# The first three u tiles of the input projection, in quarters between the adaLN blocks

## The chip, the cores and the metric

The kernel runs on the eight cores of one Trainium2 chip, each with its own part of the sequence, without exchange between them. The time is that of the slowest core, in microseconds of the device. The engines of a core are TensorE (PE, its weight loads PEld), VectorE (DVE), ScalarE (ACT), GpSimd (POOL) and SyncE (SP); the last two issue most of the transfers.

## The reference

One layer of a decoder: an adaptive LayerNorm, one input projection for attention and a state space model (SSM) side by side, an output projection, and a feed-forward block. What matters here is its beginning:

```python
mod = (jax.nn.silu(c) @ w_ada + b_ada)            # 2048 x 12288
shift1, scale1, gate1, shift2, scale2, gate2 = ...
h    = _layer_norm(x) * (1 + scale1) + shift1      # 520 rows on each core
proj = h @ w_in                                    # q, k, v, f_logit, u
...
x  = LN1(alpha * x + (1 + gate1) * mix)            # gate1 to gate2 are wanted later
h2 = LN0(x) * (1 + scale2) + shift2
x  = LN2(alpha * x + (1 + gate2) * W_down relu(W_up h2)^2)
```

All is float32. The projections are made of three products of a split into a high and a low part each (`hi*hi + lo*hi + hi*lo`), so each weight slot is converted on ScalarE (the high part) and subtracted on VectorE (the low part, called its split below) before TensorE can use it.

## The kernel before, in words

**The adaLN stage.** The weights of the first 4096 columns of `w_ada` (shift1 and scale1) come as 64 loads of 0.5 MB, issued by POOL into a ring of 11 buffers. TensorE takes them in order, two for each step of a loop over `n = 0, 2, ..., 62`; "block n" is the step that takes loads n and n+1. Eight loads make a group of 512 columns (`m = n // 8`): ScalarE copies the group's bank (`ada_part`), TensorE sums it over partition groups (`ada_sum(m - 1)`, at `n % 8 == 4`), VectorE adds the bias (`ada_bias`). The order of the groups is such that after groups 2j and 2j+1 the rows k = 4j to 4j+3 of h (128 columns of the model each, 16 in all) can be modulated: `modulate(j)` on VectorE and `modulate_high(j)` on ScalarE.

**The input projection.** Its columns are tiles of 128: eight of u (c = 0 to 7), one of the forget gate, eight of k, then q and v. A tile is two weight slots of 0.5 MB (`s` = 0, 1), each for eight of the 16 rows k, six matmuls for one k (two halves of the 520 rows, three products). The weights are loaded by SP in order of slots; up to slot 33 they have two raw buffers only, so slot g + 2 is asked for when the split of slot g is done (`RAW_BEFORE`). The split parts have three buffers: slot g + 3 is converted when the matmuls of slot g are done (`w_used`).

**Between the two.** The first three u tiles (`EARLY = 3`) have their first slots as slots 0, 1, 2 and their second as 3, 4, 5. The first ones run within the adaLN stage, whole (8 k), after blocks 40, 46 and 52; the second ones follow the stage. From slot 3 on the remaining 128 loads of `w_ada` (for the gates and the second modulation) are spread among the matmuls (`ADA_AT`, in `between(g, k8)`): two blocks in slots 3, 4, 5, 6, somewhat fewer later. They have a ring of four buffers only.

Each engine works its list strictly in the order written out in the program. Other work of the stage: the turning of x on TensorE (`turn_rows`, `keep_rows`), the offsets of the cached pages' decay (`offs`, a matmul after block 28 into bank 7, then `page_decay` on VectorE, and a store by POOL, `dk_st`), and the SSM's input matrix (`gain_spread`, after block 36, into banks 6 and 7, then `ssm_in_matrix` on VectorE, which tile 2 waits for, since it uses the same banks). The buffers `lfr` and `pre` of the page decay lie over the low parts of slots 0 and 1.

Of the kernel before, what the change touches and what calls it, by code (L numbers as in the profile page):

```python
# [34 lines left out]
H = 8  # L35
# [3 lines left out]
PAGE = 128  # L39
PAGES = PAST // PAGE  # L40
# [23 lines left out]
EARLY = 3  # L64
# [19 lines left out]
ADA1 = 8  # L84
ADA2 = len(ADA_ORDER) - ADA1
CPAD = 2 * ADA2 - 2
EARLY_AT = [40, 46, 52]

EXPS = [1, 2, 3, 4, 5, 6, 7, 8, 16, 32, 64]

# [24 lines left out]
NRAW, NW = 3, 3  # L115
# [62 lines left out]
def program(nc, a, o):  # L178
    with ExitStack() as ctx:
        base, end = 16512, 229368  # L180

        def at(name, shape, off, dt=F32):
            n = 4
            for s in shape[1:]:
                n *= s
            assert off % 4 == 0 and base + off + n <= end, (name, off, n)
            return nc.alloc_sbuf_tensor_at(name, shape, dt, offset=base + off)
# [3 lines left out]
        def S(name):  # L191
            if name not in sems:
                sems[name] = ctx.enter_context(nc.semaphore(name))
            return sems[name]
# [16 lines left out]
        later = cons[0:PAGES, 192:208]  # L211
# [81 lines left out]
        braw = at("braw", [P, 2, 8, NST], R0 + 43008)  # L293
        gsp = at("gsp", [P, 2, GP, 2, GC], R0 + 47104)
        gtmp = [at(f"gtmp{i}", [P, 8, NST], R0 + 55296 + 2048 * i) for i in range(2)]
        lfr = at("lfr", [PAGES, H, PAGE], W0 + 4096 * (NRAW + NW))
        pre = at("pre", [PAGES, H, PAGE], W0 + 4096 * (NRAW + NW + 1))

        kT = at("kT", [P, H, NR_], R0)
        uT = at("uT", [P, 8, NR_], R0 + 16640)  # L300
# [102 lines left out]

        def w_low(e, g):
            e.wait_ge(S("w_hi"), g + 1)
            if g == 0:
                e.wait_ge(S("dk_st"), 16)
            nc.vector.tensor_tensor(wlo[W_SLOT[g]][:, :], raw[RAW_SLOT[g]][:, :], whi[W_SLOT[g]][:, :].bitcast(F32),  # L408
                                    ALU.subtract).then_inc(S("w_lo"), 1)
# [210 lines left out]
        def gain_spread(e):  # L620

            e.wait_ge(S("gain"), 1)
            e.wait_ge(S("D_pre"), 1)
            for i in range(2):
                for k in range(8):
                    mm = nc.tensor.matmul(ps[6 + i][:, k * NST:k * NST + NST],
                                          gsp[:, i, 4 * k:4 * k + 4, :, :].rearrange("p g r c -> p (g r c)"), nsel,
                                          start=True, stop=True)
            mm.then_inc(S("gain_t"), 1)
# [48 lines left out]
        def page_decay(e, own):  # L678

            e.wait_ge(S("offs"), 1)  # L680
            own(V.tensor_copy(offs[:, :], ps[7][0:PAGES, 0:H]))
            V.tensor_tensor(pre[:, :, :], offs[:, :].unsqueeze(2).to_broadcast([PAGES, H, PAGE]), pre[:, :, :],
                            ALU.subtract).then_inc(S("D_pre"), 1)

# [9 lines left out]

            return 6 if c == 2 else 2 * (c % 2)

        def proj_mm(e, c, s, between):

            b, g = proj_bank(c), tile_slot(c, s)
            if s == 0 and c > 2:  # L700
                e.wait_ge(S("pj_ev"), c - 1)
            if s == 0 and c == 2:
                e.wait_ge(S("Bb"), 2)
            if s == 0 and c in VT_[0:2]:
                e.wait_ge(S("q_row"), c - VT_[0] + 1)
            w_ready(e, g)
            for k8 in range(8):
                k = 8 * s + k8
                if c == 0:
                    e.wait_ge(S("m_lo"), k + 1)  # L710
                hw, lw = whi[W_SLOT[g]][:, k8 * P:k8 * P + P], wlo[W_SLOT[g]][:, k8 * P:k8 * P + P]
                for x, w in ((xhi, hw), (xlo, hw), (xhi, lw)):
                    st, en = x is xhi and w is hw and k == 0, w is lw and k == KC - 1
                    nc.tensor.matmul(ps[b][:, 0:HALF[0]], w, x[:, k, 0:HALF[0]], start=st, stop=en)  # L714
                    mm = nc.tensor.matmul(ps[b + 1][:, 0:HALF[1]], w, x[:, k, HALF[0]:], start=st, stop=en)  # L715
                if k8 == 7:
                    mm.then_inc(S("w_used"), 1)
                between(g, k8)

        def proj_src(c):  # L720
            b = proj_bank(c)
# [953 lines left out]
        def _(e):  # L1675
# [12 lines left out]
                keep_rows(e, t)  # L1688
            ada_part(e, 2)
            modulate_high(e, 0)  # L1690
            ada_part(e, 3)
            modulate_high(e, 1)
            w_high(e, 0)
            ada_part(e, 4)
            w_high(e, 1)
            w_high(e, 2)
            ada_part(e, 5)
            modulate_high(e, 2)
            ada_part(e, 6)
            w_high(e, EARLY)  # L1700
            ada_part(e, 7)
            modulate_high(e, 3)
            for g in range(EARLY + 1, 2 * EARLY):
                w_high(e, g)
            for n in range(NB3):
                b_rows(e, n)

# [85 lines left out]
        @block.tensor  # L1793
        def _(e):
            e.wait_ge(S("cons_in"), 16)
            e.wait_ge(S("silu"), 1)

            def between(g, k8):

                if g in PAIRS and k8 in (3, 7)[:len(PAIRS[g])]:  # L1800
                    ssm_in(e, PAIRS[g][k8 // 4])
                for h in range(H - 1):
                    if (g, k8) == (tile_slot(VT_[h + 1], 1), 3):
                        v_turn(e, h)
                if (g, k8) == (tile_slot(VT_[0], 0), 3):
                    q_turn(e, 1)
                for i in range(4):
                    if (g, k8) == (P_AT + i, 2):
                        p_scores(e, i)
                    if (g, k8) == (P_AT + 1 + i, 0):  # L1810
                        p_turn(e, i)
                for i in range(3):
                    if (g, k8) == (PV_AT[i], 6):
                        p_values(e, i)
                if (g, k8) == (P_AT + 4, 4):
                    d_new(e)
                if (g, k8) == (Q1 + 10, 1):
                    ada_sum(e, ADA1)
                if (g, k8) in PAGE_AT:
                    d_scores(e, PAGE_AT[g, k8])  # L1820
                if (g, k8) in ADA_AT:
                    ada_mm(e, 8 * ADA1 + 2 * ADA_AT.index((g, k8)))
            turned = 0
            for n in range(0, 8 * ADA1, 2):
                ada_mm(e, n)
                if n % 8 == 4 and n >= 8:
                    ada_sum(e, n // 8 - 1)
                if n in (10, 12, 16, 18, 20):
                    turn_rows(e, turned)
                    turned += 1  # L1830
                if n == 28:
                    e.wait_ge(S("totl"), 1)
                    nc.tensor.matmul(ps[7][0:PAGES, 0:H], later, totl[:, :], start=True, stop=True).then_inc(
                        S("offs"), 1)
                if n == 36:
                    gain_spread(e)
                if n in EARLY_AT:
                    proj_mm(e, EARLY_AT.index(n), 0, between)
            ada_sum(e, ADA1 - 1)
            for c, half in TILES[EARLY:]:  # L1840
                proj_mm(e, c, half, between)
            q_mm(e, 0)
            q_mm(e, 1)
            for c in VT_:
                for half in range(2):
                    proj_mm(e, c, half, between)
            v_turn(e, H - 1)
            ssm_y(e)
            v_sample(e)
            p_values(e, 3)  # L1850
            d_turn(e, 0)
            glu_mm(e, 0)
            p_rows_turn(e)
            glu_mm(e, 1)
            d_turn(e, 1)
            d_turn(e, 2)
            d_turn(e, 3)
            wo_mm(e, 0, range(1))
            d_turn(e, 4)
            wo_mm(e, 0, range(1, 8))  # L1860
            d_values(e, range(PAGES + 1))
            wo_mm(e, 0, range(8, 11))
            d_rows_turn(e)
            wo_mm(e, 0, range(11, 16))
            wo_mm(e, 1, range(16))
            x1_scales(e)
            h2_turn(e)
            for kind, f in BLOCKS:
                if kind == "up":
                    up_mm(e, f)  # L1870
                else:
                    down_mm(e, f)
            y_scales(e)

        @block.vector
        def _(e):
# [12 lines left out]
            ssm_gain(e, own)  # L1889
            ada_bias(e, 1)  # L1890
            modulate(e, 0)
            ada_bias(e, 2)
            page_decay(e, own)
            ada_bias(e, 3)
            modulate(e, 1)
            w_low(e, 0)
            w_low(e, 1)
            ssm_in_matrix(e, own)
            w_low(e, 2)
            page_index(e, own)  # L1900
            ada_bias(e, 4)
            ada_bias(e, 5)
            modulate(e, 2)
            ada_bias(e, 6)
            w_low(e, EARLY)
            ada_bias(e, 7)
            modulate(e, 3)
            for g in range(EARLY + 1, 2 * EARLY):
                w_low(e, g)
            for s in range(EARLY, WS0 + 1):  # L1910
                if s + 2 >= 2 * EARLY:
                    w_low(e, s + 2)
# [187 lines left out]
```

## Time and profile before

| | |
|---|---|
| Three runs, median (lowest to highest) | 1139.47 us (1114.63 to 1197.03) |
| Profiled execution, its own time | 1111.45 us |
| Span of its slowest core (core 4); of all cores | 1109.5 us; 1089.6 to 1109.5 us |
| TensorE busy | 1007.3 us (91%) |
| VectorE, ScalarE, GpSimd busy | 817.0, 591.4, 152.2 us |
| Transfers | 314.17 MB, mean 283 GB/s |
| Mean granted clock of TensorE, core 4 | 0.952 |

The rows are of core 4. A busy TensorE is not one at its peak: its matmuls are pipelined, and the granted clock has two levels, 2.4 GHz (1.00) and 1.2 GHz (0.50). An engine's idle time costs only where that engine, or who waits for it, is on the chain that ends last.

### The profile page before, as it was taken

Reading aid. Unit: us, or ns where it says so; the run is one execution under the profiler, and the core shown is the slowest. Engines: PE = TensorE matmul, PEld = TensorE weight load, DVE = VectorE, ACT = ScalarE, POOL = GpSimd, SP = SyncE. Lnnn points to the kernel's source line nnn. Section 1 sums busy time; section 2 is a strip of 40 time slices with the busy share of each in tenths; the row PEclk is TensorE's granted clock in tenths of the full one; section 3 lists DMA queues with packets and bytes.
Section 4 is the critical chain, followed back from the end, with each engine's and each line's share of the span. In section 5 each row is a group of like instructions: output and inputs, shape, how many; then the busy total and the mean of one; then the engine's idle time right before and its main releaser. Section 6 shows DMA issues by size and latency. Waiting matters only on the chain.

```text
span 1109.5 us, 16344 instructions; the slowest of 8 cores (1089.6 to 1109.5 us)
## 1 busy us (share of the span) xinstructions
PE 1007.3 (91%) x6333; PEld 670.4 (60%) x6333; DVE 817.0 (74%) x1376; ACT 591.4 (53%) x843; POOL 152.2 (14%) x254
## 2 busy tenths in 40 slices
PE   1679989999899999999997879999999999999998
PEld 0236667777677777777885545355555555555553
DVE  7375384879698687794672529888888888888888
ACT  1132154757487564423222627167777777777773
POOL 3241212212122210111334120000000000000000
PEclk9975979999999999999998989699999999999998
DMA  8999978898778886855566979999999999999992
GB/s 274 341 324 326 293 237 256 265 294 257 245 266 268 285 281 221 282 176 174 214 219 212 318 243 293 338 329 327 344 327 336 326 338 335 331 335 329 332 339 100
DMA packets 88076, 314.17 MB, mean 283 GB/s; under 512 B 12008, under 2 KB 12472, under 8 KB 87152
## 3 DMA queue, kind: packets, MB, share of 16 engines
q1 hardware_dynamic: 54112, 191.61, 52.3%
q0 software_dynamic: 33568, 121.27, 33.3%
q8 instruction: 50, 0.82, 0.3%
q10 hardware_dynamic: 320, 0.26, 0.1%
q14 instruction: 26, 0.21, 0.1%
HBM read 311.72 MB, written 1.38 MB: 282 GB/s over the span
## 4 chain that ended last, share of the span: by engine, by line
PE 60%; DMA 22%; DVE 10%; ACT 3%; issue 3%; POOL 1%; SPq 0%; POOLq 0%; ACTq 0%; DVEq 0%
DMA adr<-ada 14%; PE psb L714 9%; PE psb L1345 9%; PE psb L715 8%; PE psb L1347 8%; PE psb L1346 8%; PE psb L436 7%; DVE wlo L408 4%; DMA rawx<-wst 3%; DMA raw<-wst 3%; ACT whi L402 2%; DMA rawn<-wst 2%; DMA pg<-cv,idx 1%; PE psb L1411 1%; PE psb L915 1%
## 5 line engine op out<-in xcount | busy, mean ns | idle before, releaser
L436 PE MATMUL psb<-adr,scT 128*32 128x512 f32 x768 | 114.5, 678 | 61.5 <-DMA adr<-ada 56.3
L421 POOL DMA_DIRECT2D adr<-ada x192 | 104.1, 547 | 399.2 <-PE psb L436 354.5
L408 DVE TENSOR_TENSOR wlo<-raw,whi 128x1024 fp32r<-128x1024 f32 x95 | 115.0, 1222 | 49.9 <-ACT whi L402 48.9
L408 DVE TENSOR_TENSOR wlo<-rawx,whi 128x1024 fp32r<-128x1024 f32 x100 | 118.7, 1222 | 13.4 <-ACT whi L402 12.8
L402 ACT ACTIVATE whi<-raw 128x1024 fp32r<-128x1024 f32 x95 | 99.5, 1059 | 54.3 <-PE psb L715 30.3
L714 PE MATMUL psb<-xhi,whi 128*128 128x256 f32 x400 | 125.7, 314 | 3.1 <-DVE wlo L408 3.1
L714 PEld LDWEIGHTS psb<-xhi,whi 128*128 128x128 f32 x400 | 76.7, 192 | 69.3 <-issue 63.7
L402 ACT ACTIVATE whi<-rawx 128x1024 fp32r<-128x1024 f32 x100 | 103.2, 1058 | 25.1 <-PE psb L1347 16.6
L715 PE MATMUL psb<-xlo,whi 128*128 128x264 f32 x400 | 115.4, 288 | 0.0
L715 PE MATMUL psb<-xhi,whi 128*128 128x264 f32 x400 | 115.1, 288 | 0.0
L715 PE MATMUL psb<-xhi,wlo 128*128 128x264 f32 x400 | 114.8, 287 | 0.0
L714 PE MATMUL psb<-xhi,wlo 128*128 128x256 f32 x400 | 113.9, 285 | 0.0
L714 PE MATMUL psb<-xlo,whi 128*128 128x256 f32 x400 | 113.8, 284 | 0.0
L1345 PE MATMUL psb<-whi,hhi 128*72 128x512 f32 x256 | 102.6, 401 | 3.6 <-DVE wlo L408 3.5
L1345 PE MATMUL psb<-whi,rhi 128*72 128x512 f32 x256 | 103.7, 405 | 2.3 <-DVE wlo L408 0.3
L1347 PE MATMUL psb<-wlo,hhi 128*72 128x512 f32 x256 | 101.9, 398 | 0.0
L1346 PE MATMUL psb<-whi,hlo 128*72 128x512 f32 x256 | 101.6, 397 | 0.0
L1347 PE MATMUL psb<-wlo,rhi 128*72 128x512 f32 x256 | 100.7, 393 | 0.0
L1346 PE MATMUL psb<-whi,rlo 128*72 128x512 f32 x256 | 100.7, 393 | 0.0
L408 DVE TENSOR_TENSOR wlo<-rawr,whi 128x1024 fp32r<-128x1024 f32 x68 | 81.1, 1222 | 13.7 <-ACT whi L402 13.6
L402 ACT ACTIVATE whi<-rawr 128x1024 fp32r<-128x1024 f32 x68 | 70.1, 1056 | 38.6 <-PE psb L1347 34.0
L715 PEld LDWEIGHTS psb<-xhi,whi 128*128 128x128 f32 x400 | 77.1, 193 | 0.0
(322 smaller groups left out, 1898.3 us busy)
## 6 DMA issues: line engine op xcount, KB each, us to landing
adr<-ada POOLq DMA_DIRECT2D x192, 512.0 KB, 13.6
rawx<-wst SPq DMA_DIRECT2D x100, 512.0 KB, 18.3
raw<-wst SPq DMA_DIRECT2D x95, 512.0 KB
rawr<-wst SPq DMA_DIRECT2D x68, 512.0 KB, 18.5
rawp<-wst SPq DMA_DIRECT2D x38, 512.0 KB, 19.0
rawm<-wst SPq DMA_DIRECT2D x24, 512.0 KB, 18.7
rawn<-wst SPq DMA_DIRECT2D x22, 512.0 KB, 18.8
xrow<-x SPq DMA_DIRECT2D x4, 1024.0 KB, 15.7
```

Of the source, the lines that this page charges most:

```text
L402: nc.scalar.activation(whi[W_SLOT[g]][:, :], raw[RAW_SLOT[g]][:, :], ACT.Copy).then_inc(S("w_hi"), 1)
L408: nc.vector.tensor_tensor(wlo[W_SLOT[g]][:, :], raw[RAW_SLOT[g]][:, :], whi[W_SLOT[g]][:, :].bitcast(F32), ALU.subtract).then_inc(S("w_lo" ...
L421: e.dma_start(adr[ADA_SLOT[n]][:, :, :].rearrange("p k n -> p (k n)"), a["ada"][n]).then_inc(S(f"adr{ADA_SLOT[n]}"), 16)
L436: mm = nc.tensor.matmul(ps[4][32 * j:32 * j + 32, :], scT[:, k, c0:c0 + 32], adr[ADA_SLOT[n + j // 2]][:, j % 2, :], start=k < 4 and m <= ...
L714: nc.tensor.matmul(ps[b][:, 0:HALF[0]], w, x[:, k, 0:HALF[0]], start=st, stop=en)
L715: mm = nc.tensor.matmul(ps[b + 1][:, 0:HALF[1]], w, x[:, k, HALF[0]:], start=st, stop=en)
L915: nc.tensor.matmul(ps[6 + i], B3[n % NB3][:, i, :], u3[n % 2][:, 0:SEQ], start=True, stop=True)
L1345: nc.tensor.matmul(acc, hi[:, k, :], hw, start=first, stop=False)
L1346: nc.tensor.matmul(acc, lo[:, k, :], hw, start=False, stop=False)
L1347: return nc.tensor.matmul(acc, hi[:, k, :], lw, start=False, stop=last)
L1411: return nc.tensor.matmul(ps[bank][0:OWN, :], pick[32 * i:32 * i + 2, :], rt[32 * i:32 * i + 2, n * CW:n * CW + CW], start=True, stop=True)
```

## The change

The first three u tiles are cut into quarters of four k. Three rounds of three quarters run within the adaLN stage, after blocks 32, 34, 36 (k 0 to 3), 40, 46, 52 (k 4 to 7) and 54, 58, 60 (k 8 to 11); the last quarters (k 12 to 15) stay behind the stage. There the adaLN blocks that were spread over eight k of slots 3, 4, 5 stand before the four that are left: two places for each k.

For this the modulation needs its splits earlier. The page offsets move from block 28 to 22 and from bank 7 to bank 0, the scale spread (`gain_spread`) from block 36 to 26, and the page decay's buffers to the low parts of slots 1 and 2. On VectorE and ScalarE the splits of slots 0, 1, 2 move to between groups 2 and 3 (in front of modulation 1, around the input matrix), and those of slots 3, 4, 5 in front of modulation 3. The order of the loads in both queues is the same.

```diff
-EARLY_AT = [40, 46, 52]
+EARLY_AT = [[32, 34, 36], [40, 46, 52], [54, 58, 60]]
...
-        lfr = at("lfr", [PAGES, H, PAGE], W0 + 4096 * (NRAW + NW))
-        pre = at("pre", [PAGES, H, PAGE], W0 + 4096 * (NRAW + NW + 1))
+        lfr = at("lfr", [PAGES, H, PAGE], W0 + 4096 * (NRAW + NW + 1))
+        pre = at("pre", [PAGES, H, PAGE], W0 + 4096 * (NRAW + NW + 2))
...
         def w_low(e, g):
-            if g == 0:
+            if g == 2:
                 e.wait_ge(S("dk_st"), 16)
...
         def gain_spread(e):
             e.wait_ge(S("gain"), 1)
-            e.wait_ge(S("D_pre"), 1)
...
-            own(V.tensor_copy(offs[:, :], ps[7][0:PAGES, 0:H]))
+            own(V.tensor_copy(offs[:, :], ps[0][0:PAGES, 0:H]))
...
-        def proj_mm(e, c, s, between):
+        def proj_mm(e, c, s, between, part=range(8)):
...
+            late = s == 1 and c < EARLY
+            if s == 0 and c == 0 and part[0] == 0:
+                e.wait_ge(S("D_pre"), 1)
-            if s == 0 and c == 2:
+            if s == 0 and c == 2 and part[0] == 0:
                 e.wait_ge(S("Bb"), 2)
-            for k8 in range(8):
+            for k8 in part:
                 k = 8 * s + k8
+                if late and k8 >= 4:
+                    between(g, 2 * k8 - 8)
+                    between(g, 2 * k8 - 7)
...
-                between(g, k8)
+                if not late:
+                    between(g, k8)
...
# ScalarE
             modulate_high(e, 0)
+            w_high(e, 0)
             ada_part(e, 3)
-            modulate_high(e, 1)
-            w_high(e, 0)
-            ada_part(e, 4)
             w_high(e, 1)
             w_high(e, 2)
+            modulate_high(e, 1)
+            ada_part(e, 4)
             ada_part(e, 5)
             modulate_high(e, 2)
+            w_high(e, EARLY)
+            w_high(e, EARLY + 1)
             ada_part(e, 6)
-            w_high(e, EARLY)
+            w_high(e, EARLY + 2)
             ada_part(e, 7)
             modulate_high(e, 3)
-            for g in range(EARLY + 1, 2 * EARLY):
-                w_high(e, g)
...
# TensorE
-                if n == 28:
+                if n == 22:
                     e.wait_ge(S("totl"), 1)
-                    nc.tensor.matmul(ps[7][0:PAGES, 0:H], later, totl[:, :], start=True, stop=True).then_inc(
+                    e.wait_ge(S("x_val"), 17)
+                    nc.tensor.matmul(ps[0][0:PAGES, 0:H], later, totl[:, :], start=True, stop=True).then_inc(
                         S("offs"), 1)
-                if n == 36:
+                if n == 26:
                     gain_spread(e)
-                if n in EARLY_AT:
-                    proj_mm(e, EARLY_AT.index(n), 0, between)
+                for q in range(3):
+                    if n in EARLY_AT[q]:
+                        s, k8 = divmod(4 * q, 8)
+                        proj_mm(e, EARLY_AT[q].index(n), s, between, range(k8, k8 + 4))
             ada_sum(e, ADA1 - 1)
             for c, half in TILES[EARLY:]:
-                proj_mm(e, c, half, between)
+                proj_mm(e, c, half, between, range(4, 8) if c < EARLY else range(8))
...
# VectorE
             modulate(e, 0)
+            page_decay(e, own)
+            w_low(e, 0)
             ada_bias(e, 2)
-            page_decay(e, own)
-            ada_bias(e, 3)
-            modulate(e, 1)
-            w_low(e, 0)
             w_low(e, 1)
             ssm_in_matrix(e, own)
             w_low(e, 2)
+            ada_bias(e, 3)
+            modulate(e, 1)
             page_index(e, own)
             ada_bias(e, 4)
             ada_bias(e, 5)
             modulate(e, 2)
+            w_low(e, EARLY)
+            w_low(e, EARLY + 1)
             ada_bias(e, 6)
-            w_low(e, EARLY)
+            w_low(e, EARLY + 2)
             ada_bias(e, 7)
             modulate(e, 3)
-            for g in range(EARLY + 1, 2 * EARLY):
-                w_low(e, g)
```

## Rows read from the trace of the kernel before

**Rows 1.** Stages: length; PE, PEld, DVE, ACT, POOL busy; clock; transfer share; GB/s.

```profile
0.00:138.50 138.50, 91.21 (x578) 53.26 (x579) 73.32 (x192) 28.68 (x49) 41.74 (x76) 0.87 0.96 312
138.50:176.00 37.50, 31.97 (x214) 23.37 (x215) 24.79 (x102) 16.47 (x27) 6.30 (x12) 0.85 0.79 243
176.00:430.00 254.00, 242.37 (x1857) 191.14 (x1858) 197.87 (x447) 165.12 (x319) 50.51 (x96) 0.99 0.81 266
...
700.00:1109.00 409.00, 399.66 (x1661) 226.63 (x1659) 349.83 (x337) 276.61 (x295) 0.00 (x0) 0.96 0.96 318
```

**Rows 2.** TensorE in time, 72 to 139 us: start, duration, work, idle before.

```profile
72.01 4.13 PE L436 MATMUL psb<-adr,scT 128*32 128x512 f32 x24 [0.72 <-ACT gpart L449]
...
83.34 1.94 PE L436 MATMUL psb<-adr,scT 128*32 128x512 f32 x8 [2.87 <-DMA adr<-ada]
...
90.01 7.07 PE L626 MATMUL psb<-cons,gsp 128*128 128x64 f32 x32
...
113.10 0.38 PE L714 MATMUL psb<-xhi,whi 128*128 128x256 f32 x1
...
119.08 2.78 PE L436 MATMUL psb<-adr,scT 128*32 128x512 f32 x24
121.79 1.05 PE L458 MATMUL psb<-cons,gpart 128*128 128x2 f32 x8
...
136.82 1.87 PE L458 MATMUL psb<-cons,gpart 128*128 128x2 f32 x8 [0.71 <-ACT gpart L449]
138.54 0.56 PE L714 MATMUL psb<-xhi,whi 128*128 128x256 f32 x1
```

**Rows 3.** Two windows of five microseconds, columns as in group 1.

```profile
90.00:95.00 5.00, 5.00 (x25) 5.00 (x25) 4.71 (x13) 3.50 (x5) 0.00 (x0) 0.50 1.00 346
...
110.00:115.00 5.00, 5.00 (x43) 3.16 (x36) 2.96 (x6) 0.60 (x1) 3.14 (x6) 1.00 0.65 193
```

**Rows 4.** POOL in order of time, adaLN loads 53 to 56.

```profile
110.66 2.09 POOL L421 DMA_DIRECT2D adr<-ada  x4 [7.38 <-PE psb L436]
```

**Rows 5.** The chain that ended last, behind the stage.

```profile
147.39 0.28 issue
...
148.19 9.68 DMA adr<-ada
...
220.75 7.29 DMA adr<-ada
```

**Rows 6.** TensorE in order of time, the seventh late adaLN block.

```profile
174.87 1.07 PE L436 MATMUL psb<-adr,scT 128*32 128x512 f32 x8 [2.08 <-DMA adr<-ada]
```

**Rows 7.** VectorE in order of time: gains, page decay, splits, input matrix, modulation 2.

```profile
68.22 1.67 DVE L616 TENSOR_SCALAR gsp<-prm,cons 128x512 f32<-128x512 f32 x4
...
77.48 1.21 DVE L682 TENSOR_TENSOR pre<-offs,pre 16x1024 f32<-16x1024 f32 x1
...
95.51 1.22 DVE L408 TENSOR_TENSOR wlo<-raw,whi 128x1024 fp32r<-128x1024 f32 x1
...
101.73 0.68 DVE L638 TENSOR_TENSOR gtmp<-psb,braw 128x512 f32<-128x512 f32 x1
...
108.92 2.29 DVE L648 TENSOR_TENSOR Blo<-Bb,Bhi 128x2048 fp32r<-128x2048 f32 x1
...
123.16 2.70 DVE L539 TENSOR_SCALAR xv<-xv,modT 128x512 f32<-128x512 f32 x8
125.76 2.53 DVE L544 TENSOR_TENSOR xlo<-xv,xhi 128x520 fp32r<-128x520 f32 x4
```

**Rows 8.** Transfers issued up to 150 us: KB each, median us to landing.

```profile
adr<-ada POOLq DMA_DIRECT2D x72, 512.0 KB, 13.6
...
dk_d<-pre POOLq DMA_DIRECT2D x1, 64.0 KB, 10.5
```

**Rows 9.** SP's queue: the load of slot 2.

```profile
96.76 0.33 SPq L393 DMA_DIRECT2D raw<-wst  x1
```

**Rows 10.** ScalarE in order of time: the conversion of slot 2.

```profile
105.28 1.06 ACT L402 ACTIVATE whi<-raw 128x1024 fp32r<-128x1024 f32 x1 [4.72 <-DMA raw<-wst]
```

## The prediction

> **What bounds the kernel now.** I read the busy time by stage first [rows 1]. The last column group is to be read as a pair: which of TensorE and the transfers is near its limit. In the adaLN stage, up to 138.5 us, the transfers run at a share of 0.96 and TensorE is busy for 91 of 138.5 us; up to about 86 us it waits for adaLN blocks (a row says "DMA adr<-ada" in brackets) [rows 2]. From 176 us to the end the relation turns: TensorE is busy for 242 of 254 us in the projections and for 400 of 409 in the feed-forward. So work that leaves the later stage for idle TensorE time of the first is worth its length, if that time is idle, and if the later stage does not wait for something else.
>
> The second look, at TensorE in order of time [rows 2], says that from about 86 us the idle time is gone: the scale spread (90.01, 7.07 us), two times six microseconds of u tile and the adaLN blocks follow each other to 138.54 with gaps under 1 us. The third, the five-microsecond windows [rows 3], shows why the transfers nevertheless have holes there: at 110 to 115 us their share is 0.65, and POOL, which issues adaLN loads, had waited 7.38 us for TensorE to give a buffer back [rows 4]: 11 buffers are in the ring, a u tile holds up their release. Between 90 and 95 us the granted clock is 0.50, the 1.2 GHz level, though TensorE is busy all the time.
>
> After 138.5 us the ring has only four buffers, so a pair of blocks is asked for when the pair two places earlier has been used. The chain of waits passes through these loads again and again: 9.68 us at 148, 7.29 at 221 [rows 5]. From the end of the last adaLN sum (138.54) to the seventh of the second set of blocks (174.87, after a 2.08 us wait for its load) pass 36.3 us [rows 2, 6], in which TensorE is busy for 32 of 37.5 at a clock of 0.85 [rows 1].
>
> **The change, part by part. The tiles.** 48 matmuls of half a u tile run from 113.10 to 119.08, 6.0 us [rows 2], so a quarter is 3.0 us. Before, three halves (18.0) lie in the stage and three behind it; after, nine quarters (27.0) lie in it and three (9.0) behind. 9.0 us is thus moved, and 9.0 is the most that the move itself can bring. Nothing is removed.
>
> **Early parts that cost nothing.** The page offsets move to block 22 and bank 0 and wait for the last kept rows; behind them stands block 24, which waits until 72.01 for its bank anyway [rows 2], so nothing is lost. The scale spread moves from block 36 to 26, at about 74.7; the products it needs end at 69.9 [rows 7], and its wait for the page decay goes to the first quarter. It takes 7.07 us at 0.50 clock [rows 2, 3], half of that at full clock; which it gets can't be read, I take 5.0 and keep 3.5 and 7.1 for the range. It now stands where TensorE waits for loads a little later (2.87 us at 83.34, and two shorter ones), which covers most of it. The store of the decay must land before split 2 now, no longer before split 0: 10.5 us after 78.7 [rows 7, 8], so by 90, ahead of the 95 below.
>
> **The first round of quarters.** With the spread done at 79.7, blocks 28 and 30 and a sum (1.05 us each at full clock, [rows 2]), the bank copy of 0.7 and block 32 end at 84.8. Tile 0: to 87.8; block 34: 88.9; tile 1: 91.9; block 36 and a sum: 94.0. Tile 2 needs split 2. VectorE does split 1 (1.2 us, as [rows 7] at 95.51) at about 84, then the whole input matrix, 101.73 to 111.21, 9.5 us, then split 2: 95.9. Its weight load is asked for when split 0 is done (80 instead of 96.76 [rows 9]) and needs 8.5 us by the one row that shows such a wait (asked 96.76, converted from 105.28 [rows 9, 10]), so 89: hidden by the input matrix. TensorE loses 1.9 us here. Behind split 2 stand modulation 1 on VectorE (5.2 us [rows 7]) and, on ScalarE, its high parts and the copy of block group 4; tile 2 ends at 98.9, block 38 at 100.0, group 4's copy costs 0.7.
>
> **The second round.** Block 40 ends at 101.7, tile 0 at 104.7, blocks 42 to 46 with a sum at 108.9, tile 1 at 111.9, blocks 48 and 50 at 114.0. Block 52 needs load 53. Loads 34 and 35 were there at 83.3 [rows 2]; from there 18 adaLN blocks and the weights of slots 2, 3 and 4, all asked for earlier than now, are 21 times 0.524 MB, at 340 GB/s [rows 3] 1.54 us each: 115.7. So the block is done at 116.8 and the sum at 117.9. Before, this sum ends at 122.8 [rows 2]. 4.9 us are gained here, because no whole half tile holds up the ring.
>
> **The third round** gives that back. Modulation 2 starts from that sum and ends at 123.5; split 3 at 124.8. Only now can slot 5 be asked for, since the weights have two raw buffers: 125.1, landed at 133.5 with the 8.5 us of above, converted and split (1.05 and 1.22) at 135.9. TensorE: tile 2's second quarter to 120.9, block 54 to 122.0, a wait for split 3 to 124.8, tile 0 to 127.8, blocks 56 and 58, tile 1 to 132.9, block 60 and its sum to 135.0. Tile 2 runs from 135.9 to 138.9, block 62 to 140.0, copy 0.7, last sum, which took 1.87 us at the lower clock [rows 2], to 142.2. Before this point was 138.54: the stage ends **3.7 us later**, with 9.0 us more work in it. The bounds: 139.0 if neither load holds TensorE up (it reaches block 52 at 114.0 and tile 2's third quarter at 135.0, 1.7 and 0.9 sooner, and the last sum has the full clock), 147.3 with a load of slot 5 as long as the adaLN ones, 13.6 [rows 8]. A first round at half clock first eats the 1.7 us before block 52.
>
> The Trainium skill, DMA: Bandwidth & Descriptors, section on queues, rings and completion order, says that each DMA engine takes turns between the queue rows that have work, a packet from each. By that a weight load would land after twice its own bytes, an estimate of 3.1 us; the trace has 8.5. By the rule tile 2 would start at 135.0 instead of 135.9, when TensorE gets there, and the total would be 0.9 us less. I go by the row.
>
> **Behind the stage.** The three late quarters have all six adaLN places of the old halves, so only 1.5 us of matmuls lie between two blocks. The first late block starts at once (before, 12 matmuls came first), the tile then waits for modulation 3, some 3.7 us after the sum. From here the four-buffer ring sets the pace, not TensorE: a pair's cycle is the block (1.05), the way to POOL and the issue (0.28 [rows 5], and 2.09 for four, [rows 4], so 0.52), and the landing, 7.29 to 9.68 [rows 5]. I take 8.0, nearer the lower, since slots 6 and 7 are asked for before the stage ends and no longer stand beside these loads: with the release 10.0 us. Blocks 1, 3, 5, 7 are three cycles: 30.0 us from the end of the stage (27.4 to 34.6) in place of 36.3, a gain of **6.3 us**, not 9.0. What else could be late there is split 6, which stands behind the powers of the state matrix on VectorE; TensorE does not wait for it now, and needs it some 26 us after the stage's end.
>
> **The sum:** 36.3 - 30.0 - 3.7 = 2.6 us sooner at the seventh late block. From there TensorE's order and work are the same and it is busy 95% and more [rows 1], so the shift stays. The profiled execution took 1111.45 us for a span of 1109.5; 1111.45 - 2.6 = 1108.9, **1109 us**. The three runs shown lie between 1114.63 and 1197.03 with a median of 1139.47, 28.0 above the profiled execution; nothing in the program says which of these a new run resembles, so I forecast one like the profiled one and let the upper end of the range reach to a median like the one shown.
>
> **Rivals.** *The whole 9.0.* The stage ends at 138.5 as before, since the 4.9 us of the second round are kept (slot 5's load lands early and the clock is full), and the ring lands in 7.3: 36.3 - 3 x 9.1 = 9.0, so 1102.5. For it: the holes of the transfers at 110 to 115. Against it: TensorE has 9.0 us more to do in a stretch without gaps.
> *Slower, by slot 5's weights.* Its load stands beside a full adaLN queue, and ScalarE's last bank copy is queued behind its conversion, TensorE's last block behind its split. Each microsecond over 8.5 is one of the total. It decides from 11.1 us on (8.5 + 2.6); at the adaLN loads' 13.6 [rows 8] the total is 1114. Against it: the one weight load seen under a full queue took 8.5.
> *Nothing.* The quarters move, but stage end and ring together give back all of it (stage end at 142.5, cycle 10.7 us): 1111.5.
>
> **How the numbers follow.** Forecast 0.5, whole gain 0.15, slower 0.25, nothing 0.1. For an execution like the profiled one that spans 1102 to 1114; with a median 28 us above, as in the runs shown, the slower case is at 1142. Range 1102 to 1142. None of the cases leaves 2% (22 us), about what a measurement of this kernel can tell from no change: within it 0.95, faster by more 0.02, slower by more 0.03, the last two for a mechanism that I don't see.
>
> **What would show it.** In the changed profile: a sum after block 52 that ends at 116 to 120, not at 122.8; a TensorE wait for split 2 near 95 and one for split 5 near 135 behind a conversion that waited for its weights; the stage's last sum ending at 140 to 144; then adaLN blocks in pairs 10 us apart with waits for their loads, the seventh near 172. The forecast is wrong if the last sum ends by 139 (whole gain), if slot 5 lands after more than 11 us (slower), or if the late blocks don't wait for loads, so that TensorE's 9.0 us show in full.

## The result and the profile after

The change makes the kernel slower: 1129.85 us against 1127.19, both the median of 19 runs on the same chips, a ratio of 1.0065 with a 95% interval of 1.0043 to 1.0087, so 7.3 us (runs in which one die was disturbed are left out of every ratio here; the single times contain them). Forecast was 1109 after 1111.45, 2.6 us less. The profiled execution of after took 1128.98 us for a span of 1127.1. The two profiled spans differ by 17.6 us, much more than the ratio, since the profiled execution of before lies below all of its 19 runs; so I read the difference at three marks of the trace, on all eight cores, and not from the spans. Medians of the cores, us:

| | sum after block 52 ends | stage ends (last sum) | seventh late block | from stage end to it |
|---|---|---|---|---|
| before | 122.2 | 136.7 | 169.4 | 32.7 |
| changed | 123.0 | 148.0 | 176.7 | 28.7 |

At the seventh late block the changed kernel is 7.3 us behind, as much as the totals differ (7.3, with an interval of 4.8 to 9.8), so nothing shows a loss or a gain later (on core 4 alone it is 4.8, 174.87 to 179.69). The columns say where: 0.8 us up to the sum after block 52, 10.5 between it and the stage's end, and 4.0 come back behind it. The 0.8 is within the scatter of single executions: the kernel before with eight late buffers (below), the same program up to this sum, has it at 122.9.

TensorE of the changed kernel in order of time, core 4 as before (start, duration, idle time before and its cause), with the rows that answer to [rows 2, 6]:

```profile
97.16 0.55 PE L719 MATMUL psb<-xhi,whi 128*128 128x256 f32 x1 [2.53 <-DVE wlo L408]
...
120.43 1.94 PE L436 MATMUL psb<-adr,scT 128*32 128x512 f32 x8 [2.36 <-DMA adr<-ada]
122.30 1.87 PE L458 MATMUL psb<-cons,gpart 128*128 128x2 f32 x8
124.03 0.56 PE L719 MATMUL psb<-xhi,whi 128*128 128x256 f32 x1
...
142.22 0.38 PE L719 MATMUL psb<-xhi,whi 128*128 128x256 f32 x1 [1.39 <-DVE wlo L408]
...
148.63 1.05 PE L458 MATMUL psb<-cons,gpart 128*128 128x2 f32 x8 [0.72 <-ACT gpart L449]
...
153.35 0.44 PE L719 MATMUL psb<-xhi,whi 128*128 128x256 f32 x1 [2.67 <-DVE xlo L544]
...
179.69 1.07 PE L436 MATMUL psb<-adr,scT 128*32 128x512 f32 x8 [2.29 <-DMA adr<-ada]
```

Four waits are new. Tile 2's first quarter (97.16) waits for split 2; block 52 (120.43) waits for its load; tile 2's third quarter (142.22) waits for split 5; and behind the stage tile 0 (153.35) waits for modulation 3. The work behind them is slow: 0.55 and 0.44 us for a first matmul that takes 0.38 at 142.22, 1.94 for a block that takes 1.07 at 179.69, and behind the third wait the quarter as a whole, which ends at 146.85 after 4.6 us in place of 3.0. The clock has fallen there.

The chain that ended last, changed kernel, between 80 and 180 us, its long links:

```profile
80.25 15.44 DMA dk_d<-pre
95.78 1.24 DVE wlo L408
...
109.78 10.52 DMA adr<-ada
...
158.42 5.96 DMA adr<-ada
...
171.84 7.71 DMA adr<-ada
```

The page decay's store, which I had land by 90, landed at 95.7, on the chain. Load 53 (issued at 109.78) holds block 52. Behind the stage the ring's loads alternate as in [rows 5].

ScalarE and then VectorE of the changed kernel, the third round:

```profile
138.38 1.06 ACT L402 ACTIVATE whi<-raw 128x1024 fp32r<-128x1024 f32 x1 [7.09 <-DMA raw<-wst]
```

```profile
95.78 1.23 DVE L408 TENSOR_TENSOR wlo<-raw,whi 128x1024 fp32r<-128x1024 f32 x1 [2.13 <-DMA dk_d<-pre]
...
124.48 2.70 DVE L539 TENSOR_SCALAR xv<-xv,modT 128x512 f32<-128x512 f32 x8
127.08 2.53 DVE L544 TENSOR_TENSOR xlo<-xv,xhi 128x520 fp32r<-128x520 f32 x4
129.52 1.22 DVE L408 TENSOR_TENSOR wlo<-raw,whi 128x1024 fp32r<-128x1024 f32 x1
...
140.87 0.17 DVE L469 TENSOR_TENSOR modT<-psb,badaT 128x8 f32<-128x8 f32 x1 [8.99 <-PE psb L458]
140.96 1.22 DVE L408 TENSOR_TENSOR wlo<-raw,whi 128x1024 fp32r<-128x1024 f32 x1
```

Modulation 2 follows the sum, split 3 ends at 130.7, and only then slot 5's weights are asked for; they are converted at 138.38, after 7.1 us of waiting for the load, and split at 140.96, right behind group 6's bias. The conversion had ended at 139.44; the bias, which stands ahead of the split in VectorE's list, had waited for TensorE's sum behind block 60.

The transfers, in stretches of core 4 (last two columns: share and GB/s), first before, then changed:

```profile
0.00:120.30 120.30, 75.29 (x454) 42.59 (x458) 66.72 (x177) 23.97 (x42) 37.02 (x67) 0.86 0.96 310
122.80:138.50 15.70, 13.42 (x105) 9.40 (x105) 6.60 (x15) 4.71 (x7) 2.39 (x5) 0.93 0.99 320
138.50:176.00 37.50, 31.97 (x214) 23.37 (x215) 24.79 (x102) 16.47 (x27) 6.30 (x12) 0.85 0.79 243
```

```profile
0.00:120.30 120.30, 71.33 (x482) 40.44 (x482) 66.66 (x177) 23.92 (x42) 36.99 (x71) 0.94 0.97 311
123.00:149.70 26.70, 24.40 (x162) 19.51 (x166) 8.87 (x17) 6.70 (x9) 2.31 (x5) 0.81 0.81 259
149.70:180.00 30.30, 22.04 (x136) 13.88 (x140) 22.53 (x100) 14.40 (x25) 6.28 (x12) 0.83 0.69 208
```

Up to 120.3 us both kernels have moved the same, 310 and 311 GB/s at a share of 0.96 and 0.97. It loses some afterwards: 259 and 208 GB/s in place of 320 and 243.

What changed up to there is the order of the bytes. Load 53 alone, first before, then changed, and behind it the stretch from the use of load 35 to the landing of load 53 (last two columns as above):

```profile
L421 POOL DMA_DIRECT2D adr<-ada x1: 530/530/530, 110.7 to 110.7; - x1
...
DMA to landing us min/median/max: 5.6/5.6/5.6
...
83.30:116.20 32.90, 31.00 (x177) 21.72 (x178) 18.57 (x32) 6.70 (x9) 7.36 (x14) 0.66 0.95 306
```

```profile
L421 POOL DMA_DIRECT2D adr<-ada x1: 527/527/527, 109.8 to 109.8; - x1
...
DMA to landing us min/median/max: 10.5/10.5/10.5
...
87.20:120.30 33.10, 25.73 (x184) 17.59 (x184) 13.41 (x25) 4.50 (x7) 9.56 (x18) 0.88 1.00 324
```

Load 53 is asked for 0.9 us sooner and lands 4.1 us later, at 120.3 in place of 116.2 (medians of the six cores whose trace has the landing: 119.4 and 115.8). Before, it was there more than 4 us ahead of block 52; now TensorE comes to block 52 at 118.1 and waits. The stretch holds 10.7 MB in place of 10.1: slot 4's weights, asked for at 97.0 in place of 112.4, now stand ahead of this load.

### The profile page after: what moved, and what is told of

Its sections match the earlier page's. It is cut to its first block, busy times and chain, and to the rows that moved or that the text cites. A ratio compares the mean times of both kernels' runs of the same rounds, so it can differ in the third digit from the quotient of the medians.

```text
span 1127.1 us, 16346 instructions; the slowest of 8 cores (1111.7 to 1127.1 us)
## 1 busy us (share of the span) xinstructions
PE 1018.2 (90%) x6333; PEld 675.0 (60%) x6333; DVE 817.8 (73%) x1376; ACT 591.0 (52%) x843; POOL 149.6 (13%) x254
## 4 chain that ended last, share of the span: by engine, by line
PE 60%; DMA 23%; DVE 10%; ACT 3%; issue 2%; POOL 1%; POOLq 0%; ACTq 0%; DVEq 0%
DMA adr<-ada 11%; PE psb L719 10%; PE psb L720 8%; PE psb L1351 8%; PE psb L1353 8%; PE psb L1352 8%; PE psb L436 7%; DMA raw<-wst 4%; DVE wlo L408 4%; DMA rawx<-wst 3%; ACT whi L402 2%; DMA rawr<-wst 2%; PE psb L1422 2%; DMA dk_d<-pre 1%; PE psb L1417 1%
## 5 line engine op out<-in xcount | busy, mean ns | idle before, releaser
L719 PEld LDWEIGHTS psb<-xhi,whi 128*128 128x128 f32 x400 | 77.7, 194 | 80.3 <-issue 70.9
L720 PE MATMUL psb<-xlo,whi 128*128 128x264 f32 x400 | 116.8, 292 | 0.0
L720 PE MATMUL psb<-xhi,wlo 128*128 128x264 f32 x400 | 116.2, 291 | 0.0
L719 PE MATMUL psb<-xhi,wlo 128*128 128x256 f32 x400 | 115.4, 289 | 0.0
L719 PEld LDWEIGHTS psb<-xhi,wlo 128*128 128x128 f32 x400 | 78.5, 196 | 0.0
```

## The experiments

Five theories. **Third round**: the chain behind the sum after block 52 ends the stage late. **Store**: split 2 waits for the page decay's store. **Clock**: TensorE's quarters behind waits run at 1.2 GHz. **Transfers**: they hold block 52, whatever TensorE's order. **Ring**: behind the stage four buffers set the pace. All times below are medians of the eight cores of a profiled execution; totals are ratios to the kernel before.

**Two rounds.** The third round goes back behind the stage, its splits with it.

```diff
-EARLY_AT = [[32, 34, 36], [40, 46, 52], [54, 58, 60]]
+EARLY_AT = [[32, 34, 36], [40, 46, 52]]
-            late = s == 1 and c < EARLY
+            late = False
-                proj_mm(e, c, half, between, range(4, 8) if c < EARLY else range(8))
+                proj_mm(e, c, half, between, range(8))
...
# ScalarE, VectorE: slots 3, 4, 5 in the order of the kernel before
```

> The changed kernel without its third round (k 8 to 11 go back behind the stage, and the splits of slots 3, 4, 5 to their old places); the first two rounds, the early scale spread and the early splits stay. The theory of the third round says that the chain behind the sum after block 52 (modulation 2, split 3, the load of slot 5, its split, tile 2, the last blocks) is what ends the stage late: without it the stage ends at 136 to 139 us (median of the cores; before 136.7, changed 148.0), the seventh late block at 169 to 172 (169.4, 176.7), the total within 0.3% of before. The theory of the page decay's store (split 2 waits for it, TensorE stands still and its clock falls) says that the cost is made earlier and stays: the stage ends at 142 or later and the total is 0.4 to 0.7% over before.

Measured: sum after block 52 at 123.1, stage end 139.2, seventh block 172.3, total 1.001 (0.9984 to 1.0036). The third round is 8.8 us of the stage's end and about 0.55 of the 0.65%. The first two rounds alone neither gain nor cost anything that the totals can tell, although they put a quarter of each tile between blocks 32 and 38 and so into time in which TensorE waited for loads. At the marks they lose: the stage ends 2.5 us later than before and the seventh block comes 2.9 later, just past what the theory of the third round allowed. From the sum to the stage's end pass 16.1 us in place of 14.5, with 3.0 us less of tile work in between; on core 4 TensorE waits for loads there, the longest of these waits in this row:

```profile
131.20 1.93 PE L436 MATMUL psb<-adr,scT 128*32 128x512 f32 x8 [2.08 <-DMA adr<-ada]
```

**The third round alone.** The first two are joined to whole halves at blocks 40, 46, 52.

```diff
-EARLY_AT = [[32, 34, 36], [40, 46, 52], [54, 58, 60]]
+EARLY_AT = [[40, 46, 52], [40, 46, 52], [54, 58, 60]]
```

> The changed kernel with its first two rounds joined at blocks 40, 46 and 52, as whole halves like before; the third round stays. The theory of the third round says that the stage ends as late as in the changed kernel, 146 to 149 us, and the total is 1.005 to 1.009 of before. The theory of the store says that split 2 is no longer what TensorE waits for near 95 us (tile 2 comes only after block 52), so that the sum after block 52 comes at 120 to 122 as before and the stage ends near 143, total 1.001 to 1.003.

Measured: sum at 123.7, stage end 148.1, seventh block 176.9, total 1.0054 (1.0033 to 1.0075): the changed kernel again, without its first round. The theory of the store said 120 to 122 for the sum and 143 for the stage's end, as TensorE does not wait for split 2 near 95 us here; it fails.

**Without the store's wait.**

```diff
-        pre = at("pre", [PAGES, H, PAGE], W0 + 4096 * (NRAW + NW + 2))
+        pre = at("pre", [PAGES, H, PAGE], W0 + 4096 * (NRAW - 1))
...
         def w_low(e, g):
-            if g == 2:
-                e.wait_ge(S("dk_st"), 16)
...
         def ada_load(e, n):
+            if n == ADA_SLOT.index(NADR + NADR1):
+                e.wait_ge(S("dk_st"), 16)
```

> The changed kernel with the page decay in a buffer of its own (the raw buffer that the adaLN ring takes only at load 67, which waits for the store instead): split 2 no longer waits for the store. The theory of the store says that split 2 starts about 2 us sooner, right behind the input matrix, tile 2's first quarter then runs at full clock (3.0 us instead of 5.4), and the gain of 4 to 5 us goes through to the end: sum after block 52 at 118 to 120 (median 123.0 now), stage end at 143 to 144, total 1.002 of before. The theory of the third round says that load 53 holds block 52 in any case, so that the stage ends within 1.5 us of 148.0 and the total stays at 1.005 to 1.008.

Measured: sum at 121.8, stage end 147.6, total 1.0044 (1.0017 to 1.007). On core 4 split 2 now starts at 93.4, but block 52 waits for its load as before (2.29 us, to 120.1): the store costs 1.1 us of this sum and 0.4 of the stage's end, and the two totals' intervals overlap.

**TensorE kept busy.**

```diff
+            def keep_busy(count):
+                for _ in range(count):
+                    nc.tensor.matmul(ps[1][:, 272:512], xhi[:, 0, 0:P], xhi[:, 0, 0:240], start=False, stop=False,
+                                     skip_group_check=True)
...
+                if n == 50:
+                    keep_busy(20)
                 for q in range(3):
                     if n in EARLY_AT[q]:
+                        if n in (36, 54, 60):
+                            keep_busy({36: 20, 54: 12, 60: 8}[n])
```

> The changed kernel with 60 further matmuls (128x240, results not used) put where TensorE stands still: 20 before the first quarter of tile 2, 20 after block 50, 12 and 8 before the third quarters of tiles 0 and 2. The theory of the clock says that the quarters behind these waits run at 1.2 GHz (5.4 instead of 3.0 us, three of them, and blocks and sums between) and that this is most of the 7.5 us that the stage ends later than forecast: with TensorE kept busy the quarters take 3.0 us, the stage ends at 141 to 143 us, the total comes to 0.999 to 1.003 of before. The rival, that waits for splits and loads set the end and the slow quarters lie in their shadow, says that the clock rises but the stage end moves by less than 2 us, total 1.005 to 1.009.

Two windows of five microseconds on core 4, first of the changed kernel, then of this one (clock in the third column from the end):

```profile
95.00:100.00 5.00, 2.84 (x13) 2.87 (x14) 4.11 (x11) 1.98 (x4) 0.01 (x1) 0.55 0.97 333
120.00:125.00 5.00, 4.57 (x20) 2.94 (x21) 0.69 (x3) 0.00 (x0) 0.53 (x1) 0.50 0.96 328
```

```profile
95.00:100.00 5.00, 4.28 (x36) 2.95 (x39) 4.96 (x14) 3.16 (x5) 0.82 (x2) 1.00 1.01 329
120.00:125.00 5.00, 5.00 (x45) 4.02 (x41) 3.80 (x11) 2.82 (x5) 0.53 (x1) 1.00 1.02 314
```

The clock goes from the lower level to the higher in both, 0.55 and 0.50 to 1.00. The Trainium skill, TensorE: Matmul & The Clock Gate, part 1, has the lower level as the state that activity releases; this run agrees. The sum comes at 121.5, the stage ends at 145.5, 2.5 us sooner, the total is 1.0029 (1.0011 to 1.0047). This lies between the two expectations: at the stage's end, and still at the seventh block (174.2), the clock is 2.5 of the 7.3 us; by the totals it is about half of the loss, but their intervals touch.

**Both together**: the last two edits in one kernel.

> The changed kernel with the page decay's own buffer and the 60 filling matmuls together. If the store's wait and the clock are why the sum after block 52 comes at 123.0 and not at 117.9, the two together bring it to 118 to 119.5, the stage's end to 142 or less and the total to 0.998 to 1.002. If the transfers hold block 52, the sum comes no sooner than 120.5, the stage ends at 144 to 146 and the total stays at 1.002 to 1.005, as with the filling matmuls alone.

Measured: sum at 122.4, stage end 146.4, seventh block 175.0, total 1.006 (1.0026 to 1.0093). Neither store nor clock is why block 52 comes late: load 53 is asked for at 106.9 here, 2.1 us sooner than in the changed kernel, and lands at 119.8, no sooner than the 119.4 there (medians). That the total is not better than with the filling matmuls alone is within the two intervals.

**Fewer bytes.** The direct test of the transfers: loads 32 to 53 leave out half of their weights, so only the stage's times are read.

```diff
         def ada_load(e, n):
+            m = 1 if 32 <= n < 54 else 2
-            e.dma_start(adr[ADA_SLOT[n]][:, :, :].rearrange("p k n -> p (k n)"), a["ada"][n]).then_inc(
+            e.dma_start(adr[ADA_SLOT[n]][:, 0:m, :].rearrange("p k n -> p (k n)"), a["ada"][n][:, 0:CW * m]).then_inc(
```

> The changed kernel with the adaLN loads 32 to 53 cut to half their bytes: it leaves out the loading of half of the weights of shift1 and scale1 in these blocks and computes with what lies in the buffers. Its total means nothing; it is for the stage. If the transfers hold block 52, its wait for a load is gone and the sum after it comes at 116 to 119 us, near the 117.9 of the forecast, and the stage ends some 24 to 25 us after it, at 140 to 144. If TensorE's order, the store and the clock hold it, the sum stays at 121 to 123.

TensorE of core 4, blocks 48 to 52 in one row without a wait:

```profile
110.66 2.78 PE L437 MATMUL psb<-adr,scT 128*32 128x512 f32 x24
```

The sum comes at 115.4 (median), 7.6 us sooner, the stage ends at 142.4, the seventh block comes at 172.2, so 4.4 of the 7.6 us are left there. So the order in which TensorE works would allow the sum at 115; the bytes do not (with fewer of them the store and the weights land sooner too, of which the two runs above price the store).

**Eight late buffers**, once in the changed kernel, once in the one before. Loads 64 to 111 use four buffers of the first ring as well, which lie free until the forget gate's tile; those are first asked for after block 62.

```diff
-            (0, 1, 2, NADR + NADR1)[a % 4] for a in range(NADA)]
+            (0, 1, 2, NADR + NADR1, 3, 4, 5, 6)[a % 8] if a < 112 else
+            (0, 1, 2, NADR + NADR1)[a % 4] for a in range(NADA)]
...
         def ada_load(e, n):
+            if n == 8 * ADA1 + 4:
+                e.wait_ge(S("ada_used"), 8 * ADA1)
```

> The changed kernel with eight buffers instead of four for the late adaLN loads 64 to 111 (four buffers of the first ring are free until the forget gate's tile; the four new ones are asked for after block 62). The theory of the ring says that the 28.7 us (median of the cores) from the stage's end to the seventh late block are set by the two pairs in flight: with four pairs they fall to 20 to 24, and the total, 1.0065 of before in the changed kernel, to 0.998 to 1.003. The rival, that transfers at their full rate or TensorE's own work set this stretch, says that it stays at 27 or more and the total at 1.005 to 1.008.

> The kernel before with the same eight buffers for the late loads 64 to 111 and nothing else. The theory of the ring says that the 32.7 us (median of the cores) from the stage's end to the seventh late block hold 5 to 8 us of waiting, which now go: 25 to 28, total 0.992 to 0.997 of before. The rival, that TensorE's matmuls between the blocks set this stretch, says 31 to 33 and 0.998 to 1.002.

The stretch behind the stage, core 4 of the kernel before with eight buffers (to be read against the row of [rows 1] with the same limits):

```profile
138.50:176.00 37.50, 37.50 (x285) 29.00 (x284) 27.74 (x110) 21.48 (x37) 8.41 (x16) 0.96 0.99 329
```

TensorE is busy for 37.5 of 37.5 us instead of 32.0, at a clock of 0.96, and the transfers rise from 243 to 329 GB/s. In the changed kernel the stretch falls from 28.7 to 22.6, the total to 0.9985 (0.9963 to 1.0006); in the kernel before from 32.7 to 27.1, the total to **0.9942 (0.9915 to 0.997)**, the lowest ratio of this study and faster than both kernels. All four figures lie within what the theory of the ring said: the ring was the pace. The distance between the two, 0.43%, or 4.5 us at the seventh block (169.3 and 164.8), is what the change costs with eight buffers.

**Which quarter of the third round costs**, with eight late buffers: once tile 0's third quarter stays behind the stage, once tile 2's.

```diff
-EARLY_AT = [[32, 34, 36], [40, 46, 52], [54, 58, 60]]
+EARLY_AT = [[32, 34, 36], [40, 46, 52], [-1, 58, 60]]      # and late tiles (1, 2)
...
+EARLY_AT = [[32, 34, 36], [40, 46, 52], [54, 58, -1]]      # and late tiles (0, 1), split 5 behind modulation 3
```

> The changed kernel with eight late buffers (stage end 146.7 us, seventh late block 169.3, total 0.9985 of before) and the third quarter of tile 0 left behind the stage, where it stood before; those of tiles 1 and 2 stay in. The theory of the cover says that this quarter is what TensorE did before while modulation 3 runs, and that in the changed kernel it stands still there for 2.7 us and loses the clock: the stage ends 3 us sooner, at 143.5 to 144.5, the stretch behind it stays at 22 to 23.5, the seventh block comes at 166 to 167.5 and the total is 0.995 to 0.997. The rival, that a quarter costs the same on either side of the stage's end, says that the stretch grows by the 3.0 us of the quarter: seventh block at 169 to 170, total 0.997 to 1.000.

> The same with the third quarter of tile 2 left behind the stage instead, and the split of slot 5 with it. The theory of slot 5 says that its load (asked for only after split 3) ends the stage late: without it the stage ends 5 us or more sooner, by 141.5, and the seventh block comes at 167 or before, total 0.995 to 0.997. The theory of the cover says that TensorE has 3.0 us less before the stage's end and 3.0 us more behind a wait for modulation 3 that stays: stage end 143 to 144, seventh block 168.5 to 170, total 0.997 to 1.000.

Without tile 0's quarter: stage end 146.4, seventh block 169.1, total 1.0 (0.9983 to 1.0016): nothing gained. TensorE and ScalarE of core 4 show why:

```profile
139.28 0.58 PE L722 MATMUL psb<-xhi,whi 128*128 128x256 f32 x1 [3.89 <-DVE wlo L409]
```

```profile
136.92 1.06 ACT L403 ACTIVATE whi<-raw 128x1024 fp32r<-128x1024 f32 x1 [8.85 <-DMA raw<-wst]
```

TensorE has 3.0 us less to do and waits 3.9 us for split 5 instead, its weights having come no sooner: here split 5 follows its conversion at once, on all eight cores. Without tile 2's quarter: stage end 142.6, 4.1 us sooner, seventh block 167.0, total 0.9968 (0.9945 to 0.9991). The theory of the cover said 143 to 144 and 168.5 to 170, that of slot 5 by 141.5 and 167: nearer to the second. The stretch behind the stage grew by 1.8 us only, not by the quarter's 3.0. So of these two quarters it is the one that needs slot 5 that costs more, by the marks (2.3 us at the seventh block against 0.2); the intervals of the two totals still overlap, and that of the changed kernel with eight buffers (0.9963 to 1.0006) overlaps both.

## Why the prediction was wrong

**The step that failed** is the second round: "block 52 needs load 53 ... 115.7. So the block is done at 116.8 and the sum at 117.9 ... 4.9 us are gained here". On core 4 the sum ended at 124.2, on the median core at 123.0, no sooner than before (122.2). The wait for load 53 was too short: 115.7 forecast, 120.3 measured. I had counted 21 loads at 340 GB/s, a rate read from one five-microsecond window, from the landing of load 35 at 83.3 as it was before. In the changed kernel that load was used at 87.2, and the mean of the next 33 us was 324 GB/s. The late start is 3.9 of the 4.6 us. Slot 2's weights and the store, which now stand in front of load 35, explain it in part; load 31 already landed 2.4 us later (78.9 in place of 76.5), when slot 2 had only just been asked for (78.3), and the cause of that is open.

A plainer reading was at hand: in the kernel before, load 53 landed at 116.2 on core 4, so that 115.7 had it land sooner than before with slot 4's weights newly in front of it. The hole at 110 to 115 us [rows 3, 4] was no room for it either: load 53 was asked for in that window (110.66), and 5.6 us to its landing is what the hole gave. Before, block 52 waited for TensorE, not for its load; the change made it wait for its load. That asking sooner does not help then is shown by the run without store and clock (asked 2.1 us sooner, landed no sooner, sum at 122.4), and that the bytes are the limit by the run with half of them (sum at 115.4). That it is slot 4's load in particular is read from the order and the bytes; no run takes it alone.

**What else missed, in size.** The third round: forecast 24.3 us from this sum to the stage's end, 25.5 on core 4, 25.0 on the median core. The size stood nearly, so the stage's end (142.2 forecast, 149.7 measured) was wrong by 7.5 us of which the step above is 6.3. The page decay's store was to land by 90 and landed at 95.7, because POOL issues it behind a load that waits for block 28, now behind the scale spread, and it took 15.4 us; worth 0.4 us of the stage's end. Half clock behind the waits: in the bounds, and in the sum only for the spread and the last sum; worth 2.5 us of stage.

**What held.** The spread behind block 26 (74.28) cost 4.1 us, 5.0 were taken. The four-buffer ring: 30.0 us from the stage's end to the seventh block were forecast and 30.0 (149.68 to 179.69) measured on core 4, a gain of 6.3; on the median core 4.0. The eight buffers show that it is the ring. That the 30.0 agrees to the tenth is luck: the chain of the changed kernel holds two loads there, of 5.96 and 7.71 us, where I had three of 8.0, and the rest is the wait for modulation 3 and tile work, part of it at the lower clock. *The rival with slot 5's weights* went the right way, by another path: the load took at most 7.6 us (asked when split 3 ended at 130.7, converted from 138.4), under the 8.5 that I had, so it was no late landing that ended the stage late. Tile 2's third quarter waited for split 5 (1.4 us, 0.9 forecast), but what held this split was group 6's bias ahead of it in VectorE's list: on all eight cores the split starts right behind the bias, 0.9 to 3.6 us after its conversion ended. The load is the next bound, close behind: the run that leaves tile 0's quarter out waits for it. *Nothing* and *the whole 9.0* fell with the second round.

By the Trainium skill's rule of turns between queue rows (DMA: Bandwidth & Descriptors, queues, rings and completion order) a weight load would have landed after an estimated 3.1 us (twice its bytes at 340 GB/s); slot 5's 7.6 us are a second row that differs from it.

**The cause, step by step.** The two earlier rounds filled idle time of TensorE, but block 52 then waited for load 53, which lands later than before, so they only moved the wait. Three quarters, 9.0 us, left a stretch where TensorE waited for the ring anyway (it gave back 4.0 us). On balance 3.0 of these 9.0 us went ahead of the sum after block 52 and 6.0 behind it (four quarters in place of tile 2's two), into the last 15 us of the stage, where TensorE had been busy 13.4 of 15.7 us. There the loss is 10.5 us and not 6.0: on core 4 the tile work between the two marks takes 16.2 us in place of 5.9, since the first and the last of the four quarters run at the lower clock (5.5 and 4.6 us), and the wait for split 5 comes on top. Without the third round the same stretch takes 16.1 us in place of 25.0. Not separated: how much of it would be left with split 5 ahead of group 6's bias.

## What to carry to other kernels

Before moving work into idle time of an engine, ask what the step after that idle time waits for: if it is a load in a stream that already runs at its full rate, the bytes ahead of that load have to shrink; to ask for it sooner brings nothing (2.1 us sooner, landed no sooner here), and a load moved ahead of it can bring it later. Work taken out of a stretch that is paced by a ring frees only what the ring does not hold, so deepen the ring first (four more buffers that lay free gave 0.58% here, the reordering lost 0.65%). And read a transfer rate from the long stretch, not from a window of five microseconds.

## What was not expected of the hardware

A store of 64 KB took 15.4 us to land beside a full load queue (10.5 before), nearly as long as the 512 KB load asked for 0.6 us after it (16.1). The clock fell to 1.2 GHz in or just behind single waits of 2.4 to 2.7 us, and behind one of 1.4, and 20 added matmuls in each of two of these waits kept it at 2.4 GHz.
